# Order of readout copies, state rounding and value rounding on three helper engines of a gated-recurrence layer

## The edit

It moves four instructions within their engines' programs and changes no operation. In the merge, VectorE copies the readout of group 14's GLA part at the end of item 1 (before: in item 2), and that of its HGRN2 part ahead of the update of group 15's GLA part (before: behind it). GpSimd rounds group 15's GLA state ahead of the sum of item 3 (before: behind it). In the third block of each pass (`st.b == 2`), ScalarE rounds the second half of the GLA values right after the first half, ahead of the exponentials for the head norms and for the GLA decay.

```diff
@@ pool_program, merge
             elif k == 3:
                 for o in range(4):
                     pool_on(e, steps[15], o)
+                pool_copy(e, 15, 1)
             elif k == 4:
-                pool_copy(e, 15, 1)
                 pool_copy(e, 15, 0)
             e.wait_ge(mrg_dve.s, mrg_dve.at(k, 1))
@@ act_step
         act_v(e, st, 0)
+        if st.b == 2:
+            act_v(e, st, 1)
         if p is not None:
             act_rstd_exp(e, p, 0)
             act_rstd_exp(e, p, 1)
@@
-        act_v(e, st, 1)
+        if st.b != 2:
+            act_v(e, st, 1)
         if st.b == 1:
@@ dve_merge
             elif k == 1:
                 dve_update(e, 14, 0)
+                dve_so(e, 14, 1)
             elif k == 2:
-                dve_so(e, 14, 1)
+                dve_so(e, 14, 0)
                 dve_update(e, 15, 1)
-                dve_so(e, 14, 0)
```

## The program it belongs to

```python
S_new = exp(b_last) * S + einsum('bhsk,bhsv->bhkv', k * exp(b_last - b), v)   # per chunk
o_a = head_rmsnorm(o_a) * silu(gr);  p_a = o_a @ w_br_gla
o_b = head_rmsnorm(o_b) * silu(hr);  p_b = o_b @ w_br_hgrn
merged = sigmoid(mg_a) * p_a + sigmoid(mg_b) * p_b
out = layer_norm(alpha * x + merged @ w_out) * ln_g + ln_b
```

## Where the time went without the edit

| | |
|---|---|
| time, median of 3 runs | 826.93 us (826.26 to 827.53) |
| the profiled execution's own time | 826.05 us |
| its span, slowest core | 824.5 us |
| spans of the 8 cores | 819.2 to 824.5 us |
| TensorE (PE) busy | 798.2 us, 97% |
| VectorE (DVE) busy | 464.3 us, 56% |
| ScalarE (ACT) busy | 428.9 us, 52% |
| GpSimd (POOL) busy | 413.6 us, 50% |

### One profiled run, no edit

The page is one execution under the profiler, slowest core; times in us unless marked ns, Lnnn a source line. Parts: engine busy times, 40 slices in busy tenths (PEclk is TensorE's granted clock), DMA queues, the critical chain, the costliest instruction groups (busy, mean ns, idle before and its releaser), DMA issues.

```text
span 824.5 us, 18378 instructions; the slowest of 8 cores (819.2 to 824.5 us)
## 1 busy us (share of the span) xinstructions
PE 798.2 (97%) x5754; PEld 478.5 (58%) x5754; DVE 464.3 (56%) x919; ACT 428.9 (52%) x734; POOL 413.6 (50%) x430
## 2 busy tenths in 40 slices
PE   5999999999999999999999999989999999999995
PEld 2566656656656656656657566545555555555442
DVE  2447658768768767678768677542121121122777
ACT  1638657648557658567557577343211211211886
POOL 5235668564667564676664666562212221221465
PEclk9999999999999999999999999999999999999998
DMA  8956845543635544526741335862508211111494
GB/s 115 165 96 104 155 97 110 129 96 98 153 78 124 135 91 98 131 75 124 166 72 61 89 97 116 155 147 103 91 12 154 52 30 22 52 52 52 156 318 171
DMA packets 51964, 89.49 MB, mean 109 GB/s; under 512 B 29296, under 2 KB 34432, under 8 KB 50720
## 3 DMA queue, kind: packets, MB, share of 16 engines
q1 hardware_dynamic: 41872, 58.88, 26.1%
q0 software_dynamic: 10000, 29.45, 22.6%
HBM read 85.18 MB, written 26.28 MB: 135 GB/s over the span
## 4 chain that ended last, share of the span: by engine, by line
PE 87%; DMA 4%; ACT 3%; DVE 2%; issue 2%; POOL 1%; DVEq 0%; SPq 0%; ACTq 0%; POOLq 0%
PE PS L726 31%; PE PS L899 26%; PE PS L739 11%; PE PS L964 7%; DMA wu<-wp 2%; PE PS L791 2%; PE PS L794 2%; PE PS L752 1%; DMA S<-s 1%; DMA kd<-keT 1%; PE PS L827 1%; PE PS L772 1%; PE PS L829 1%; PE PS L767 1%; PE PS L850 1%
## 5 line engine op out<-in xcount | busy, mean ns | idle before, releaser
L726 PE MATMUL PS<-xT,wu 128*128 128x512 bf16 x944 | 219.5, 379 | 3.0 <-DMA wu<-wp 1.2
L726 PEld LDWEIGHTS PS<-xT,wu 128*128 128x128 bf16 x944 | 88.8, 98 | 94.2 <-issue 4.0
L471 POOL TENSOR_TENSOR mT<-m,thb 128x413 bf16<-128x413 f32 (+1 forms) x40 | 42.2, 1056 | 162.4 <-DVE thb L1464 162.4
L899 PE MATMUL PS<-xT,wu 128*128 128x413 bf16 (+1 forms) x640 | 118.9, 338 | 0.6 <-DVE so L1428 0.6
L899 PE MATMUL PS<-onT,wu 128*128 128x413 bf16 (+1 forms) x640 | 118.8, 338 | 0.0
L1458 DVE SCALAR_TENSOR_TENSOR m<-tha,PS 128x413 f32<-128x413 bf16 (+1 forms) x40 | 23.4, 585 | 133.8 <-PE PS L899 128.8
L542 POOL CAST S0b<-S 128x1024 bf16<-128x1024 f32 x32 | 33.4, 1045 | 123.8 <-DVE S L1420 66.1
L899 PEld LDWEIGHTS PS<-xT,wu 128*128 128x128 bf16 x640 | 62.3, 98 | 49.8 <-issue 0.8
L1182 ACT ACTIVATE tha<-PS 128x413 bf16<-128x413 f32 (+1 forms) x40 | 20.7, 517 | 135.2 <-PE PS L899 135.2
L899 PEld LDWEIGHTS PS<-onT,wu 128*128 128x128 bf16 x640 | 62.2, 98 | 48.8
L739 PE MATMUL PS<-wu,xT 128*128 128x256 bf16 x768 | 89.4, 272 | 0.0
(11 more groups left out here) (165 smaller groups left out, 1279.1 us busy)
## 6 DMA issues: line engine op xcount, KB each, us to landing
S<-s SPq DMA_DIRECT2D x32, 512.0 KB, 6.5
s<-S SPq DMA_DIRECT2D x32, 512.0 KB, 4.3
wu<-wp POOLq DMA_DIRECT2D x20, 512.0 KB, 10.8
wu<-fw POOLq DMA_DIRECT2D x8, 1024.0 KB, 10.0
xtp<-xtok SPq DMA_DIRECT2D x16, 512.0 KB, 5.6
y<-xn SPq DMA_DIRECT2D x16, 512.0 KB, 3.9
onT<-wp POOLq DMA_DIRECT2D x7, 512.0 KB, 11.2
xT<-xb POOLq DMA_DIRECT2D x3, 1024.0 KB, 12.7
```

The costliest lines, as they stand in the source:

```text
L471: e.tensor_tensor(mT[:, dc, t0:t0 + n], m1[k % 2][:, 0:n], thb[k % 2][:, 0:n], op=ALU.add).then_inc(mt_pool.s, mt_pool.up(k))
L726: mm = e.matmul(bank[:], lhsT=wslot(st.p, piece)[:, col:col + 128], rhs=xT[:, c, X0 + st.t0:X0 + st.t0 + BLK], start=(c == 0), stop=(c == 7))
L899: mm = e.matmul(bank[:, 0:n], lhsT=wu[:, 2 * (dc % 3) + q // 2, w0:w0 + 128], rhs=rhs, start=(c == 0), stop=(c == 7))
```

## Forecast, written ahead of the run

TensorE, busy for 97% of the span, was taken to bound the kernel. Gains of 1.3 (third steps) + 1.1 (merge copies) + 0.4 (rounded state) = 2.8 us gave 824.3 us, range 822.9 to 826.2.

## Timing with the edit

The edit hardly moved the run time (-0.39%).

The changed kernel took 824.17 us (median of 12 runs) against 827.03 us for the one before (12 runs beside them). The ratio is 0.9961, with a 95% interval of 0.9949 to 0.9972: 2.9 us less, and between 2.3 and 4.2 us less by the interval. The forecast was 824.3 us. The ratios leave out the slow runs, in which the cores of one die show a lower granted clock: here one of the twelve after the change (854.11 us, cores 6 and 7 at 0.95), and with the experiments one of the value copies alone (891.17 us) and three of the kernel before (966 to 978 us). The profiled execution's slowest core, core 1, spans 821.4 us, against 824.5 us before; the eight cores span 817.3 to 821.4 us.

What follows compares the result with a forecast made beforehand.

Steps and rivals of the forecast that it cites:

- The third steps: Third step of a pass: ScalarE's earlier second value copy frees TensorE's bank for the next projection; 1.3 of 1.6 us gained.
- the later exponentials: Third steps: two exponentials move 0.6 us back, but the work needing them comes later; 1.3 of 1.6 us is taken.
- The merge: Readout copies moved ahead remove waits of 2.15 and 0.55 us; of 2.7 us, 1.1 is kept.
- the step about the load: Merge: state load still lands at 548.8 us, so the product starts near 549.8; the rest becomes a wait for the update.
- The rounded state: Merge: rounding of the last state no longer waits for a merge sum; 0.4 us gained.
- The way it could have stayed the same: Later exponentials delay GpSimd's products and state conversions 0.6 us, last load a microsecond; time stays 826.6 us; within 0.2%: 0.22.

## Looking back

### Why the prediction was right, and where a step of it was off

**The cause.** The kernel is bound by TensorE, and the change took away six places (five in the cores whose state load came early) at which TensorE stood waiting for a PSUM bank or a rounded state that another engine could have given sooner, had its program not had something else ahead of it. The time fell from 827.03 to 824.17 us. With ScalarE's value copies moved alone, the kernel took 826.1 us against 827.52; with VectorE's readout copies and GpSimd's rounding in the merge moved alone, 825.51 us. In the traces the four stretches of the step loop concerned, each from one step's norm product to the next's, went from 122.14 to 120.55 us on the mean of the cores and the merge became 1.4 us shorter: 1.6 + 1.4 = 3.0 us. The forecast had 1.3 us for the steps and 1.5 us for the merge. That its 824.3 us met the measured 824.17 us so closely is in part luck, as one term was 0.3 us short, the other 0.1 us long, and the interval of the measured gain is two microseconds wide.

**The third steps: the mechanism right, the size 0.3 us short.** Foretold were 1.3 us out of 1.6 us of waits for ScalarE's second value copy, in the third steps of passes 2 to 4. The waits vanished in every core, and where nothing followed, the three stretches shortened by 0.57, 0.84 and 0.57 us: 2.0 us, more than the waits had on record. On the mean 1.6 us was left. In the third step of the first pass there was no such wait, and nothing changed: 31.68 us from its norm product to the next before, 31.69 us after. There TensorE has no norm products for the samples' outputs, which take two PSUM banks of the ring in the third steps of the later passes. In one core of the kernel before, its projection started at 106.11 us while the second value copy still ran (105.78 + 0.60 = 106.38 us), so it took another bank than the one that copy reads.

**What came back.** The prediction held back 0.3 us against the later exponentials, with nothing measured for its size. By the two main profiles 0.4 us came back. But 0.24 us of that lie behind the 12th step (30.06 us on the mean before, 30.30 after), as waits for transposed keys, and the runs do not show that the move caused them. Two other kernels that kept ScalarE's order took 30.21 and 30.28 us there, against 30.27 and 30.30 us in the two others with the copies moved, so the 30.06 us was a lucky profile. What only the moved order shows is the stretch behind the 7th step. With the old order no core of three profiles took over 30.61 us; with the new one six of 24 cores took 30.19 to 30.79 us where the others took 30.03, which is 0.12 us on the mean, and in three of the six a product waits 0.5 to 0.6 us for a state of VectorE. Taken over three kernels each, the four stretches sum to 122.1 to 122.4 us with the old order and to 120.6 to 120.7 us with the new one, a gain of 1.65 us between the means. Whether the 0.5 us by which ScalarE's exponentials now lag makes that state late was not tried and stays open.

**The merge: the sum right, the step about the load wrong as a rule.** The claim was that the state load would land late, as in the core that was read, so that of 2.7 us for the readout copies only 1.1 us would be kept, and a wait for the update would stand in its place. Where the load is late this is what happens: in one core the product started 1.02 us after the update's start, for which the forecast had 0.97 us (549.8 against 548.83). But the load was late only in three of the eight cores after the change. Its update began 5.7 to 8.5 us after the issue, by core, and 5.9 to 8.8 us before the change, though both orders issue it 3.6 us ahead of the last readout of group 14. With a load of a quarter of the bytes, which takes it out of the question, the stretch from the last readout of the samples' group 14 to the first of group 15 takes 11.17 us in the old order and 9.92 us in the new one, in every core. That fixed 1.25 us, and not a share of the 2.15 us, is what the move is worth when the load comes early.

When the load is late it is worth a little more. Then the old order needs 8.27 us from the start of the update to the readout behind it (in one core 13.49 us for the stretch, of which 5.22 us lie ahead of the update) and the new one 6.63 us (in one core 11.55 us, of which 4.92 us lie ahead), which is 1.64 us. So two rules hold, to 0.01 us, in every core of all the kernels run. With X for the time from the last readout of group 14 to the start of the update, the stretch is the longer of 11.18 us and X + 8.27 us in the old order, and the longer of 9.92 us and X + 6.63 us in the new one. With the X that the cores had before the change, the new order would have taken 10.5 us on the mean, which is what it took with its own: in single cores the load's luck is large, on the mean it was nothing. From 1.25 and 1.64 us one takes 0.13 us that the new order gives back right behind the stretch. So the 1.1 + 0.4 = 1.5 us of the forecast is the gain of a core with a late load, which the core that was read had been; a core with an early load gains 1.1 us.

**The rounded state: right.** The prediction was that GpSimd's rounding of the last GLA state would no longer wait for a sum of the merge. TensorE's wait of 0.39 us for it went in every core, and with it 0.56 us between the products around it. The 0.13 us that came back is the next branch product: in one core it starts at 551.18 us, just after VectorE's last update ends (548.88 + 2.15 = 551.03 us), whose bank it takes; before, that update was done 0.57 us ahead of it.

**The way it could have stayed the same: not so.** The rival was that the later exponentials would delay GpSimd's products and the state conversions, that the last state's load would land a microsecond later, and that every gain would be handed back. The change in those steps kept 1.6 of 2.0 us. The update began 3.6 us after the last readout of group 14 on the mean before and 3.5 us after the change, so the load did not land later.

### What to carry to other kernels

On an engine that is busy for 97% of the span, list its waits with their releasers and ask of each what stood ahead of the releaser in its own engine's program; a short copy that frees a bank belongs ahead of anything that may wait for a transfer. Check the same wait in all cores before you price it: here the ones that were the same everywhere (0.6 us, 0.4 us) were set by the order and came back, less 0.13 us at the next product; the one that went from nothing to 2.1 us by core was a transfer's landing, and with the copy moved, up to 1.5 us of waiting passed to the next product that hung on the same transfer. For a change of a few tenths of a per cent, measure the distance between two fixed instructions around it in every core; here a stretch held up by the order alone repeated to 0.02 us, where run times could give a gain only to a microsecond. Where such a stretch differs by core, read it in more than one kernel with the same order before you call the difference the change's doing.

### What the runs showed that was not expected

**A wait that goes gives back more than its record.** The three recorded waits of 1.6 us gave 2.0 us, the one of 0.55 us gave 0.70 and the one of 0.39 us gave 0.56: each time 0.13 to 0.17 us more. The record counts a wait from the end of the product before, and the profile models those ends. When TensorE runs on, the next product starts ahead of that end: in core 3 after the change a readout ends at 230.93 + 0.34 = 231.27 us and the projection starts at 231.13 us, 0.14 us earlier. Before, it started 0.77 us after the readout's start, of which 0.43 us were recorded as the wait; 0.77 - 0.20 = 0.57 us is what went. So price a wait of TensorE by the distance from start to start. The Trainium skill, "TensorE: Matmul & The Clock Gate", section "Step-by-step: what each phase is for", says that the 128-cycle drain of one matmul overlaps the fill of the next; the trace agrees in so far as the records overlap. An estimate from that page would be 0.05 us at 2.4 GHz; as the ends are modelled, the trace cannot say what the rest of the 0.13 to 0.17 us is.

**Equal loads land at very different times.** The same 512 KB load of the same group began to be used between 5.7 and 8.8 us after its issue, across cores and the two main profiles, and up to 9.4 us in an experiment, while other transfers (the other part's store and load, weights of 1 MB) were under way. With 128 KB VectorE waited for the load in three of the sixteen cores of the two profiles, 0.6 to 0.7 us each, and TensorE in none. The Trainium skill, "DMA: Bandwidth & Descriptors", section "Queues, rings and completion order", says that each DMA engine takes turns between the queues it has work for, a packet at a time. That fits a landing which depends on what else is in flight, but no run here took the other transfers away.
